# One of two GpSimd weight splits at five layer norms goes to VectorE

**Profiler page.** The page is one execution under the profiler, slowest core; times in us unless marked ns, Lnnn a source line. Parts: engine busy times, 40 slices in busy tenths (PEclk is TensorE's granted clock), DMA queues, the critical chain, the costliest instruction groups (busy, mean ns, idle before and its releaser), DMA issues.

```text
span 1517.8 us, 20379 instructions
## 1 busy us (share of the span) xinstructions
PE 1478.5 (97%) x7688; PEld 1247.4 (82%) x7688; DVE 874.0 (58%) x1050; ACT 684.7 (45%) x832; POOL 173.1 (11%) x169
## 2 busy tenths in 40 slices
PE   9999998999999999999999999989999999999997
PEld 7987796888878888789978888888888887788886
DVE  4766656554455544657665454664445667654545
ACT  5345454444444444444434344364434467443442
POOL 1070012100000000200040000300000325600000
PEclk9999998999999999999999999999999999999999
DMA  8753553765546665466566565566555450365551
GB/s 277 232 166 134 187 180 117 263 193 185 183 160 207 193 192 180 162 213 195 174 213 210 185 193 193 168 207 205 180 184 193 148 163 29 119 226 183 192 193 56
DMA packets 198874, 274.46 MB, mean 181 GB/s; under 512 B 9632, under 2 KB 158240, under 8 KB 198560
## 3 DMA queue, kind: packets, MB, share of 16 engines
q1 hardware_dynamic: 194304, 256.62, 52.3%
q0 software_dynamic: 4368, 16.78, 3.2%
q10 hardware_dynamic: 144, 0.26, 0.0%
HBM read 272.32 MB, written 1.31 MB: 180 GB/s over the span
## 4 chain that ended last, share of the span: by engine, by line
PE 88%; DVE 5%; ACT 3%; POOL 2%; issue 1%; DMA 1%; SPq 0%; DVEq 0%; ACTq 0%; POOLq 0%
PE ps L630 27%; PE ps L632 27%; PE ps L631 27%; PE ps L1006 1%; PE ps L674 1%; ACT big L1768 1%; DVE tmp L1944 1%; ACT whi L1344 1%; DVE wlo L1858 1%; DMA raw<-in_w_in 1%; PE ps L1072 0%; DVE stats L1932 0%; DVE st_lo L1880 0%; DVE tmp L1926 0%; DVE res L1948 0%
## 5 line engine op out<-in xcount | busy, mean ns | idle before, releaser
L1858 DVE TENSOR_TENSOR wlo<-raw,whi 128x2048 fp32r<-128x2048 f32 (+1 forms) x230 | 526.2, 2291 | 325.2 <-ACT whi L1344 324.3
L1344 ACT CAST whi<-raw 128x2048 fp32r<-128x2048 f32 (+1 forms) x241 | 456.2, 1895 | 230.3 <-PE ps L632 227.0
L630 PE MATMUL ps<-whi,st_hi 128*128 128x512 f32 (+2 forms) x1320 | 519.3, 393 | 10.9 <-DVE wlo L1858 5.9
L632 PE MATMUL ps<-whi,st_lo 128*128 128x512 f32 (+2 forms) x1320 | 509.7, 386 | 0.0
L631 PE MATMUL ps<-wlo,st_hi 128*128 128x512 f32 (+2 forms) x1320 | 509.1, 386 | 0.0
L630 PEld LDWEIGHTS ps<-whi,st_hi 128*128 128x128 f32 (+1 forms) x1320 | 247.4, 187 | 62.0 <-issue 9.5
L632 PEld LDWEIGHTS ps<-whi,st_lo 128*128 128x128 f32 (+1 forms) x1320 | 247.2, 187 | 50.5
L631 PEld LDWEIGHTS ps<-wlo,st_hi 128*128 128x128 f32 (+1 forms) x1320 | 247.7, 188 | 46.3
L630 PE MATMUL ps<-whi,hid_hi 128*128 128x512 f32 x400 | 156.1, 390 | 0.0
L632 PE MATMUL ps<-whi,hid_lo 128*128 128x512 f32 x400 | 155.8, 390 | 0.0
L631 PE MATMUL ps<-wlo,hid_hi 128*128 128x512 f32 x400 | 155.6, 389 | 0.0
(11 more groups left out here) (243 smaller groups left out, 1126.3 us busy)
## 6 DMA issues: line engine op xcount, KB each, us to landing
raw<-in_ffn_w SPq DMA_DIRECT2D x264, 512.0 KB, 4.3
raw<-in_w_gate_up SPq DMA_DIRECT2D x44, 512.0 KB, 4.8
raw<-in_w_in SPq DMA_DIRECT2D x32, 512.0 KB, 4.9
raw<-in_sgu_w_in SPq DMA_DIRECT2D x32, 512.0 KB, 4.6
raw<-in_w_down SPq DMA_DIRECT2D x22, 512.0 KB, 4.0
raw<-in_sgu_w_out SPq DMA_DIRECT2D x16, 512.0 KB, 4.8
raw<-in_kv_w SPq DMA_DIRECT2D x12, 512.0 KB, 4.2
raw<-in_w_proj_attn SPq DMA_DIRECT2D x8, 512.0 KB, 4.5
```

The costliest lines, as they stand in the source:

```text
L630: pe.matmul(o, a[0], b[0], start=start, stop=False)
L632: return pe.matmul(o, a[1], b[0], start=False, stop=stop)
L1344: act.copy(whi[:, s, 0:n], raw[:, s, 0:n]).then_inc(whi_ready, 1)
L1858: dve.tensor_tensor(wlo[:, s, 0:n], raw[:, s, 0:n], whi[:, s, 0:n].bitcast(F32), ALU.subtract).then_inc(wlo_ready, 1)
```

**Starting point.**

- time, median of 3: 1517.09 us
- profiled execution: time, span: 1519.72 us, 1517.8 us
- TensorE (PE) matmul busy: 1478.5 us, 97%
- VectorE (DVE) busy: 874.0 us, 58%
- ScalarE (ACT) busy: 684.7 us, 45%
- GpSimd (POOL) busy: 173.1 us, 11%
- chain that ended last, by engine: PE 88%, DVE 5%, ACT 3%, POOL 2%

**Task.**

```python
def layer_norm(x, g, b):
    mu = jnp.mean(xf, axis=-1, keepdims=True)
    var = jnp.mean(jnp.square(xf - mu), axis=-1, keepdims=True)
    y = (xf - mu) * lax.rsqrt(var + LN_EPS)
    return (y * g.astype(jnp.float32) + b.astype(jnp.float32)).astype(x.dtype)

def post_norm(x, sub, g, b):
    return layer_norm(DN_ALPHA * x + sub, g, b)

def swiglu(x, w1, w3, w2):
    return (jax.nn.silu(x @ w1) * (x @ w3)) @ w2
```

**Change tried.** At each of the five layer norms the second of the two units leaves the set that GpSimd splits. VectorE splits it inside `post_norm_ln`, behind the low part of block 0's first half (where there is one) and ahead of the remaining sums of block 1.

```diff
         for name in ("sgv", ("ffn", 2), "v2", "k2", ("ffn", 4)):
-            BY_POOL |= {first[name], first[name] + 1}
+            BY_POOL.add(first[name])
...
-            def post_norm_ln(n, name, halved, early=False):
+            def post_norm_ln(n, name, halved, early=False, unit=None):
...
                     add_out(n, 1, 0, halved)
                 if name is not None:
                     st_out(name, 0, part=0)
+                if unit is not None:
+                    upto(unit + 1)
                 if early:
                     sum_out(n, 1, 1, halved)
...
-            post_norm_ln(("ffn", 1), "ln0", True)
+            post_norm_ln(("ffn", 1), "ln0", True, unit=first["sgv"])
...
-            post_norm_ln("sgu", "ln1", False, early=True)
+            post_norm_ln("sgu", "ln1", False, early=True, unit=first["ffn", 2])
             swiglu(2)
-            post_norm_ln(("ffn", 2), "ln2", True)
+            post_norm_ln(("ffn", 2), "ln2", True, unit=first["v2"])
...
-            post_norm_ln(("ffn", 3), None, True)
+            post_norm_ln(("ffn", 3), None, True, unit=first["k2"])
...
-            post_norm_ln("nsa", "ln4", False, early=True)
+            post_norm_ln("nsa", "ln4", False, early=True, unit=first["ffn", 4])
...
                 split(unit)
                 var_root(n, 0)
-                split(unit + 1)
                 var_root(n, 1)
                 norm_done(n)
```

**Forecast.** TensorE, busy 97% of the span, was taken to set the time, so any new wait is paid in full. The norms' 2.3 + 1.7 + 2.2 + 0 + 1.7 = 7.9 us, taken as 7.4, gave 1524.5 us, range 1521.2 to 1526.6.

**After the run.** Slower: a run takes 0.63% more time than it did.

The changed kernel took 1526.42 us (median of 4 runs, 1524.81 to 1528.88) against 1516.96 us (4 runs) for the kernel before: ratio 1.0063, 95% interval 1.0047 to 1.0079. That is 9.5 us more. The time that went: TensorE's busy time hardly moved (1479.2 us after, 1478.5 us before); it waits longer for VectorE at four of the five layer norms.

The account below looks back on a forecast made before the run.

Parts of the forecast that it names:

- VectorE's work for block 1 lies on the path with no slack: First, second, third and fifth norms: TensorE already waits 0.83, 0.47, 0.35 and 0.45 us for VectorE, so added work delays it.
- The fourth norm hides the work: Fourth norm: TensorE transposes normed rows some 5 us after VectorE finished them, so the extra work costs 0 us.
- What comes back from GpSimd is about 0.6 us at the second and the fifth norm: Relieving GpSimd returns 0.6 us at the second and fifth norms, nothing at the first and third.
- the two ways that the prediction names: Second norm: GpSimd's split held the reciprocal root back 0.6 us; VectorE's first pass took 2.12 us, against 1.54 at the first.
- 1.7, 2.2 and 1.7 us at the second, third and fifth norm: Time added at these norms by VectorE's 2.29 us subtraction, with 0.6 us returned at the second and fifth.
- 2.3 us at the first norm: First norm: VectorE's 2.29 us subtraction ahead of block 1's statistics adds 2.3 us, with nothing returned by GpSimd.
- A little may be absorbed, so 7.4 us in place of 7.9: Across the norms: the 7.9 us sum is taken as 7.4 us, since a little may be absorbed where waits overlap.
- The other side: Block 0 goes sooner, VectorE fits the subtraction into gaps, four waits (2.1 us) go: 1515 us; chance of faster 0.03.

**Why the prediction was right in direction and short in size.**

The main cause of the outcome: the change puts 2.29 us of VectorE's work in front of the rows that TensorE waits for at four of the five layer norms, and takes away work of GpSimd that hardly anything waited for. With GpSimd left as it was and an unrelated reduction of 2.28 us put in VectorE's stream at the same five places, the kernel took 1527.39 us, 1.0059 times the time of before (interval 1.0042 to 1.0075); the changed kernel took 1526.42 us, 1.0063 times (1.0047 to 1.0079). The delay alone makes the whole loss.

A stage below is the stretch of a profiled execution from one of the five norms to the next, cut at instructions of GpSimd that both kernels have. "Longer" is against the same stage before.

- *VectorE's work for block 1 lies on the path with no slack.* Right for the sum. At the first norm TensorE's wait for block 1's normed rows grew from 0.83 us to 2.30 us. But the subtraction also stands ahead of the low part of block 0's second half, which the prediction doesn't speak of, and TensorE came to wait there: 0.56, 1.16, 1.78 and 1.13 us at the first, second, third and fifth norm, where it had not waited before. At the last three most of the added wait is this one. (The 0.35 us of before that the prediction names at the third norm stayed, at 0.34 us.) Each stage grew by about what the two waits grew by together, but for the first, where the clock (below) comes on top.
- *The fourth norm hides the work.* Right: its stage is 0.01 us longer.
- *What comes back from GpSimd is about 0.6 us at the second and the fifth norm.* Right in size: with GpSimd relieved and nearly nothing added to VectorE these two stages became 0.60 and 0.50 us shorter. Of the two ways that the prediction names, VectorE's first pass of the norm was the one that counted: at the second norm before it ended at 790.49 us, the reciprocal root already at 790.11. The pass fell from 2.12 to 1.54 us, and it did so with the delay alone, too, GpSimd's split being over by then.
- *1.7, 2.2 and 1.7 us at the second, third and fifth norm.* In the trace: 1.44, 2.13 and 1.57 us, together 0.46 us under.
- *2.3 us at the first norm.* This is the mis-sized term: the stage is 3.79 us longer. Behind the wait of 2.30 us the granted clock fell from 1.00 to 0.50, that is from 2.4 to 1.2 GHz, and matmuls started 0.43 us apart in place of 0.23. With nine matmuls of no use run in that wait, the clock stayed at 1.00 and the stage was 2.21 us longer, close to the forecast. The clock is thus worth 1.6 us there, by the traces: the timed runs of that kernel (1526.27 us) don't show the gain, and in its profiled execution the clock fell at the third norm instead, for 1.27 us. The prediction priced a wait at its own length only.
- *A little may be absorbed, so 7.4 us in place of 7.9.* The size was right: with the clock held at the first norm the five stages come to 2.21 + 1.44 + 2.13 + 0.01 + 1.57 = 7.36 us. Whether overlapping waits are the reason is not shown.
- *The other side, that TensorE would get through block 0 sooner.* It did not: with the new waits for the second half of block 0 it got through it later.

The predicted 1524.5 us was 1.9 us under the measured 1526.42 us. The traces have two things that the sum left out: 1.58 us of half clock at the first norm, and 0.31 us at the end of the span, where VectorE paused ahead of its last norm for a reason that stays open. The measured time lies only 0.2 us under the upper end of the stated range. No term of the prediction stands for the clock, so it lay inside thanks to the width of the range.

The Trainium skill, on the page "GPSIMD Engine Reference", section 3.1, gives 4497 ns for GpSimd and 2293 ns for VectorE for a subtraction of this kind's size (its row is an add of 2048 float32 columns) and keeps elementwise work on VectorE as a rule. The durations agree with this case's rows, 4.6 us and 2.29 us. The rule did not hold for this kernel's time: the engine that is half as fast was the cheaper place, since little waited for it.

**What to carry to other kernels.**

Price work by the path that it joins, not by the engine that does it faster: 2.29 us on an engine that others wait for cost more than 4.63 us on one that they don't. Where a change lengthens a wait of TensorE, look at the granted clock of the stretch behind the wait, not only at the wait: the wait of 2.30 us cost another 1.6 us in matmuls at half clock. Compare two traces stage by stage between marks that both kernels have: here the spans differed by 6.3 us and the stages by 9.25, because the kernel before, when profiled, came 2.95 us later to the first norm, in code that both kernels share.

**What the runs showed of the hardware.**

The granted clock fell to half behind waits of 2.30, 2.31 and 2.32 us at the first norm, in the three profiled executions that had them (the changed kernel, the one with the change at this norm alone, and the one with a reduction in place of the subtraction). Behind waits of 1.76 to 1.78 us at the third norm it fell in one execution of three and cost 1.27 us there. No wait of 1.16 us or less at the second norm was followed by a fall. So the same wait may cost the clock in one execution and not in another. A place ahead of the first norm, which no edit touches, shows it as well: TensorE waited 1.61 us there in the kernel before (until 130.64 us) and 1.59 us in the changed one (until 129.19 us), and the clock between 132 and 136 us was 0.57 in the first and 1.00 in the second. From there to the fifth group of matmuls of the same line behind it (L862, at 142.14 and at 139.37 us) the first took 11.50 us and the second 10.18 us. This is 1.3 of the 2.95 us by which the kernel before came later to the first norm. Whether such falls make the spread of the changed kernel's runs (1524.81 to 1528.88 us) was not tested. The Trainium skill ("TensorE: Matmul & The Clock Gate", Part 1) lists 1.2 and 2.4 GHz as the two states of the clock that one sees; the stretches agree, at 0.50 and 1.00, with mixtures only where a stretch holds a change.

While GpSimd subtracts (two inputs), the first operation of VectorE's pass of the norm, which also reads two inputs from SBUF, does not finish. Three times in the kernel before it began beside a split of GpSimd, at the second, fourth and fifth norm, with 0.78, 1.41 and 0.70 us of the split left. It took 1.33, 1.96 and 1.25 us, where it takes 0.75 us in the changed kernel, and each time it ended 0.55 us after the split did (at the second norm the split ended at 784.50 + 4.65 = 789.15 us, the operation at 788.37 + 1.33 = 789.70 us). The reduction that one kernel runs in place of the subtraction, which has one input, ran beside GpSimd's split all five times and took 2.28 us each time, no longer than the subtraction of the same width took with GpSimd at rest (2.28 us at 636.70 us in the changed kernel). The Trainium skill ("GPSIMD Engine Reference", section 1, Specifications) says that GpSimd's SBUF interfaces are shared with VectorE, with contention for instructions with two SBUF inputs; these rows agree.
